# Pooling iterations moved into the loop of the retention merge

### What is the reference?

```python
proj = x @ w_in[l]
u_pool, r_q, r_k, r_v, r_g, xa_q, gate_logits = jnp.split(proj, split_points, axis=-1)
y_pool = multiscale_pool(u_pool, w_pool_grp[l], pool_scale[l])   # causal means over 2, 4, 8, 16 tokens,
                                                                 # minus u; then a 128x128 matmul per group
...
g = jax.nn.sigmoid(gate_logits.astype(jnp.float32)).astype(x.dtype).reshape(B, S, N_BRANCHES, D_MODEL)
merged = (g[:, :, 0] * (y_pool @ w_br_pool[l])
          + g[:, :, 1] * (y_ret @ w_br_ret[l])
          + g[:, :, 2] * (y_xa @ w_br_xa[l]))
```

### What does the change do?

The loop of the pooling stage becomes a function `pool_iter(i)`, and the retention merge calls it through a hook after its 2nd, 4th, ... 32nd iteration. Its instructions are the same and in the same order. The barrier between the two stages falls away; one stands behind both. YP gets its own memory (the retention merge still reads Z), and the 16-column halo projection of each group uses PSUM bank 7 in place of bank 0.

```diff
-            def merge_branch(yT, ykeys, nkc, gta, gtb, wlist, first):
+            def merge_branch(yT, ykeys, nkc, gta, gtb, wlist, first, hook=None):
...
+                        if hook is not None:
+                            hook(it - 1)
+
...
+            YP = acc_bf16(48512, 4 * T).rearrange("p (k t) -> p k t", k=4)
...
+            def pool_iter(i):
+                gi, g = i // NG, i % NG
+                b = i % 2
+                P.op("pe", [lambda e, k=k: e.matmul(bank(4 + b), lhsT=wpv[:, k, gi * 128:(gi + 1) * 128],
+                                                    rhs=xT[:, k, g * 512:(g + 1) * 512], start=(k == 0), stop=(k == 7)) for k in range(8)],
+                     reads=wp_k + XT_ALL[g * 4:(g + 1) * 4], writes=[f"B{4 + b}"])
+                if g == 0:
+                    hb = 7 - b
...
+                P.op("act", lambda e: e.copy(out=ub[0][:, 16:UW], in_=bank(4 + b)), reads=[f"B{4 + b}"], writes=["ub0m"])
...
+                for s_ in range(gi + 1):
...
+                P.op("pe", lambda e: e.matmul(bank(6 + b), lhsT=wgrp_b[:, gi, :], rhs=pooled, start=True, stop=True),
+                     reads=["wgrp_b", "pooled"], writes=[f"B{6 + b}"])
...
+            def pool_hook(it):
+                if it % 2 == 1:
+                    pool_iter(it // 2)
 
             YT_KEYS = [f"yT{t}" for t in range(NT)]
-            merge_branch(Z, YT_KEYS, 8, "gt1a", "gt1b", ["wbr0", "wbr1"], True)
+            merge_branch(Z, YT_KEYS, 8, "gt1a", "gt1b", ["wbr0", "wbr1"], True, hook=pool_hook)
             for nm in ("gt1a", "gt1b", "wbr0", "wbr1"):
                 W.release(nm)
             P.barrier()
             _stop(3)
 
...
-            YP = Z
...
-            for gi in range(4):
-                for g in range(NG):
...
```

More of the change, by code:

```diff
@@ L717, in merge_branch @@
                                  reads=[f"tmpm{b}", mk], writes=[mk])
+                        if hook is not None:
+                            hook(it - 1)
+            UW = 16 + 512
+            ub = [acc_f32(40960 + i * 2176, UW) for i in range(3)]
+            pooled = acc_bf16(47488, 512)
+            YP = acc_bf16(48512, 4 * T).rearrange("p (k t) -> p k t", k=4)
+            wp_s, wp_k = W.get("wpool")
+            wpv = wp_s[:].rearrange("p (k n) -> p k n", k=8)
+            WINS = (2, 4, 8, 16)
@@ new lines, in pool_iter @@
+            def pool_iter(i):
[6 more added lines that the diff above has]
+                    hb = 7 - b
+                    P.op("pe", [lambda e, k=k: e.matmul(bank(hb)[:, 0:16], lhsT=wpv[:, k, gi * 128:(gi + 1) * 128], rhs=xTh[:, k, :],
+                                                        start=(k == 0), stop=(k == 7)) for k in range(8)],
+                         reads=wp_k + ["xTh"], writes=[f"B{hb}"])
+                    P.op("act", lambda e: e.copy(out=ub[0][:, 0:16], in_=bank(hb)[:, 0:16]), reads=[f"B{hb}"], writes=["ub0h"])
+                P.op("act", lambda e: e.copy(out=ub[0][:, 16:UW], in_=bank(4 + b)), reads=[f"B{4 + b}"], writes=["ub0m"])
+                cur = 0
+                for s_ in range(gi + 1):
+                    sh = 1 << s_
+                    nxt = 1 if cur != 1 else 2
+                    P.op("dve", lambda e, cur=cur, nxt=nxt, sh=sh: e.tensor_tensor(out=ub[nxt][:, sh:UW], in0=ub[cur][:, sh:UW],
+                                                                                  in1=ub[cur][:, 0:UW - sh], op=ALU.add),
+                         reads=["ub0m", "ub0h", f"ubs{cur}"], writes=[f"ubs{nxt}"])
+                    cur = nxt
+                w = WINS[gi]
+                P.op("dve", lambda e, cur=cur: e.scalar_tensor_tensor(out=pooled, in0=ub[cur][:, 16:UW], scalar=float(1.0 / w),
+                                                                      in1=ub[0][:, 16:UW], op0=ALU.mult, op1=ALU.subtract),
+                     reads=[f"ubs{cur}", "ub0m"], writes=["pooled"])
+                if g == 0:
+                    P.op("dve", lambda e, cur=cur: e.tensor_tensor(out=ub[cur][:, 16:32], in0=ub[cur][:, 16:32], in1=invcnt[:, gi, :], op=ALU.mult),
+                         reads=[f"ubs{cur}", "invcnt", "pooled"], writes=[f"ubs{cur}"])
+                    P.op("dve", lambda e, cur=cur: e.tensor_tensor(out=pooled[:, 0:16], in0=ub[cur][:, 16:32], in1=ub[0][:, 16:32], op=ALU.subtract),
+                         reads=[f"ubs{cur}", "ub0m"], writes=["pooled"])
+                if g < NG - 1:
+                    P.op("act", lambda e: e.copy(out=ub[0][:, 0:16], in_=ub[0][:, UW - 16:UW]), reads=["ub0m"], writes=["ub0h"])
+                P.op("pe", lambda e: e.matmul(bank(6 + b), lhsT=wgrp_b[:, gi, :], rhs=pooled, start=True, stop=True),
+                     reads=["wgrp_b", "pooled"], writes=[f"B{6 + b}"])
+                P.op("act", lambda e: e.activation(out=YP[:, gi, g * 512:(g + 1) * 512], in_=bank(6 + b), func=AF.Identity,
+                                                   scale=pscale[:, gi:gi + 1]),
+                     reads=[f"B{6 + b}", "pscale"], writes=[f"yp{gi}_{g}"])
@@ L724, in build_program @@
             _stop(3)
-            UW = 16 + 512
-            ub = [acc_f32(40960 + i * 2176, UW) for i in range(3)]
-            pooled = acc_bf16(47488, 512)
-            YP = Z
[L730 to L733, removed]
-            for gi in range(4):
-                for g in range(NG):
[L736 to L770, removed]
```

### What does the profiler show before the change?

The page is one execution under the profiler, slowest core; times in us unless marked ns, Lnnn a source line. Parts: engine busy times, 40 slices in busy tenths (PEclk is TensorE's granted clock), DMA queues, the critical chain, the costliest instruction groups (busy, mean ns, idle before and its releaser), DMA issues.

```text
span 2993.7 us, 30964 instructions; the slowest of 8 cores (2974.1 to 2993.7 us)
## 1 busy us (share of the span) xinstructions
PE 2276.6 (76%) x10832; PEld 1041.7 (35%) x10832; DVE 1446.8 (48%) x1996; ACT 663.8 (22%) x1023; POOL 98.6 (3%) x122
## 2 busy tenths in 40 slices
PE   1377556556955957934449999999999999999952
PEld 0233223223422422412224444444444444444410
DVE  3243343343223401344446666666666666666666
ACT  2333333332121234123231111111111111111132
POOL 0000000000000000000000000000000000000000
PEclk9999788778976978966769999999999999999975
DMA  8500000006020131121022233321333223332011
GB/s 158 169 1 1 1 1 1 1 1 85 15 42 14 32 53 15 28 51 35 29 50 35 30 43 43 43 36 29 43 43 43 36 29 43 43 43 36 8 49 63
DMA packets 110502, 113.45 MB, mean 38 GB/s; under 512 B 5264, under 2 KB 91920, under 8 KB 110352
## 3 DMA queue, kind: packets, MB, share of 16 engines
q0 software_dynamic: 97120, 73.41, 17.7%
q1 hardware_dynamic: 13232, 38.07, 4.1%
HBM read 176.48 MB, written 8.39 MB: 62 GB/s over the span
## 4 chain that ended last, share of the span: by engine, by line
PE 68%; DVE 12%; ACT 9%; issue 6%; DMA 4%; SPq 0%; DVEq 0%; ACTq 0%
PE pb L1060 15%; PE pb L1065 14%; PE pb L1080 14%; PE pb L497 6%; PE pb L702 6%; PE pb L705 4%; PE pb L909 2%; PE pb L738 2%; PE pb L814 1%; DMA ACC<-x_own 1%; DMA ACC<-x_prev 1%; DVE ACC L751 1%; DVE ACC L640 1%; ACT M L512 1%; DVE ACC L644 1%
## 5 line engine op out<-in xcount | busy, mean ns | idle before, releaser
L1083 DVE SCALAR_TENSOR_TENSOR ACC<-pb,gates,ACC 128x1024 f32<-128x1024 f32 x512 | 657.0, 1283 | 334.6 <-PE pb L1080 325.9
L1080 PE MATMUL pb<-ring,M 128*128 128x512 bf16 x2048 | 533.4, 384 | 70.6 <-DVE M L1067 37.9
L1060 PE MATMUL pb<-A,ring 128*128 128x512 bf16 x2048 | 488.1, 382 | 10.5 <-DVE gates L993 10.5
L1065 PE MATMUL pb<-A,ring 128*128 128x512 bf16 x2048 | 486.9, 381 | 0.0
L1062 ACT ACTIVATE M<-pb 128x512 f32<-128x512 f32 x256 | 152.8, 597 | 1141.2 <-PE pb L1060 1141.2
L1080 PEld LDWEIGHTS pb<-ring,M 128*128 128x128 bf16 x2048 | 200.6, 98 | 319.6 <-issue 82.5
L1060 PEld LDWEIGHTS pb<-A,ring 128*128 128x128 bf16 x2048 | 201.2, 98 | 255.4 <-issue 16.2
L1065 PEld LDWEIGHTS pb<-A,ring 128*128 128x128 bf16 x2048 | 201.3, 98 | 245.3 <-issue 6.4
L1067 DVE TENSOR_TENSOR M<-pb,M 128x512 bf16<-128x512 f32 x256 | 176.9, 691 | 152.4 <-PE pb L1065 146.1
L497 PE MATMUL pb<-ring,A 128*128 128x512 bf16 x768 | 196.8, 416 | 0.0
L702 PE MATMUL pb<-A,ring 128*128 128x512 bf16 x768 | 186.3, 387 | 2.4 <-ACT ACC L652 1.5
(11 more groups left out here) (185 smaller groups left out, 1690.8 us busy)
## 6 DMA issues: line engine op xcount, KB each, us to landing
ring<-w_exp_gate POOLq DMA_DIRECT2D x32, 512.0 KB, 7.7
ring<-w_exp_up POOLq DMA_DIRECT2D x32, 512.0 KB, 9.6
ring<-w_exp_down POOLq DMA_DIRECT2D x32, 512.0 KB, 5.4
ring<-w_in POOLq DMA_DIRECT2D x14, 1024.0 KB, 15.0
ACC<-x_prev SPq DMA_DIRECT2D x16, 512.0 KB, 4.4
ACC<-x_own SPq DMA_DIRECT2D x16, 512.0 KB, 4.3
UN<-x_own SPq DMA_DIRECT2D x16, 512.0 KB, 3.6
y_out<-UN SPq DMA_DIRECT2D x16, 512.0 KB, 2.6
```

The costliest lines, as they stand in the source:

```text
L1060: P.op("pe", [lambda e, k=k, fc=fc: e.matmul(bank(fc), lhsT=guv[:, k, fc * 128:(fc + 1) * 128], rhs=x1T[:, k, cols], start=(k == 0), stop= ...
L1065: P.op("pe", [lambda e, k=k, fc=fc: e.matmul(bank(2 + fc), lhsT=guv[:, k, 256 + fc * 128:256 + (fc + 1) * 128], rhs=x1T[:, k, cols], start ...
L1080: fl.append(lambda e, hf=hf, fc=fc: e.matmul(PB[pb][:, hf * 512:(hf + 1) * 512], lhsT=hT[sb_][:, fc, tt * 128:(tt + 1) * 128], rhs=dv[:, f ...
L1083: P.op("dve", lambda e: e.scalar_tensor_tensor(out=ACC[:, t, :], in0=PB[pb][:], scalar=gates[:, t, ei:ei + 1], in1=ACC[:, t, :], op0=ALU.m ...
```

### What were the times without the change?

| what | value |
|---|---|
| time, median of 3 runs | 2994.49 us (2994.43 to 3042.45) |
| the profiled execution | 2995.9 us, span of its slowest core 2993.7 us |
| spans of the 8 cores | 2974.1 to 2993.7 us, mean granted clock 0.896 to 0.901 |
| TensorE matmuls busy | 2276.6 us (76%) |
| VectorE busy | 1446.8 us (48%) |
| ScalarE busy | 663.8 us (22%) |
| chain that ended last | PE 68%, DVE 12%, ACT 9%, issue 6%, DMA 4% |
| load of `w_br_pool` (the pooling merge's weights) | issued at 828.27 us, 8.6 us to landing |

### What was expected?

TensorE's instruction order was taken to set the time where the change acts. Waits 0, barrier 0 and clock 0 to -10 us, likeliest -3 us, gave 2,991 us, with a range of 2,980 to 3,003 us.

### What happened to the run time?

Run time stayed within half a per cent, up by 0.16%.

The changed kernel takes 2,999.72 us against 2,996.75 us, medians of 42 runs each; the ratio is 1.0016 with a 95% interval of [1.001, 1.0022].

What follows compares the result with a forecast made beforehand.

Steps and rivals of the forecast that it cites:

- the sign: Whole kernel: a small gain, likeliest -3 us, all from the clock; chance 0.94 for within 2%.
- The waits stay nearly whole, only spread: At the pooling group matmul: TensorE's 66 us of waits stay nearly whole, spread over the merge; counted as 0.
- The barrier saves nothing: Between retention merge and pooling: the barrier of about 1 us now stands elsewhere; counted as 0.
- The clock gives 0 to 10 us, likeliest 3: Pooling projections run fast, first merge matmuls behind each wait run slow instead: 0 to -10 us, likeliest -3 us.
- A wait of 2.6 us after a long busy stretch: At the group matmul: a few waits of only 2.7 us may pass without a fall of the clock.
- A slow stretch was priced at one eight: Behind each wait: eight matmuls take 3.62 us against 1.89 us, costing 1.7 us, about 27 us for 16 iterations.
- The other side: Merge matmuls: each wait spans two slow stretches, another 27 us, about 3,020 us; 0.03 for slower by over 2%.

### Why was the prediction nearly right on the time and wrong on the sign?

**Main cause.** The change moves the pooling work, but not the point at which TensorE has to stop. In TensorE's order the group matmul stands right behind its projection and ahead of the next merge matmuls, and it needs the end of ScalarE's copy and VectorE's adds. So TensorE waits 63.5 us there after the change, and waited 66.0 us before. With the group matmul alone issued one merge iteration later, those waits fell to 14.4 us, the two stages took 163 us in place of 241, and the kernel took 0.9759 [0.9738, 0.978] of the time before (2,921.69 us in the profiled run). VectorE (63 of 241 us busy) and ScalarE (44 us) had room for pooling beside the merge: with the group matmul later they did the same work, 63 and 43 us, within 163 us. The order kept TensorE from using that room. The Trainium skill's page "PSUM — Partial Sum Buffer" states under "Engine vs sequencer instructions" that matmuls start and complete in program order. The trace agrees: TensorE idles 4.96 us at a group matmul although the merge matmuls behind it need nothing from it.

**"The waits stay nearly whole, only spread": right.** The forecast was 66 us, the measurement 63.5 us. The sum counted the difference as 0; it was -2.5 us.

**"The barrier saves nothing": right.** The wait of 1.1 us ahead of the pooling stage became one of 1.0 us ahead of the pooling merge. With all pooling iterations put back behind the merge, and the new memory and the missing barrier kept, the two stages took 237.5 to 237.9 us, as before.

**"The clock gives 0 to 10 us, likeliest 3": the step that failed.** Its first half was right: the projections, 52.6 us busy at the mostly halved clock, became 30.2 us. What they gained, the merge matmuls lost, and more: the gate matmuls went from 62.0 to 84.7 us and the branch matmuls from 60.5 to 66.2 us. The term is +5.4 us, not -3 us. With the waits' -2.5 us that makes +2.9 us, against 2.7 us measured over the two stages; the rest of the kernel's 3 to 7 us lies outside them, and its cause stays open. That the forecast of 2,991 us still came within 9 us of 2,999.72 us is partly luck: what the projections gained and the gate matmuls lost nearly cancel, and the waits gave back 2.5 us that the sum had not counted. Two assumptions were wrong.

- A wait of 2.6 us after a long busy stretch was expected to pass sometimes without a fall of the clock. Before the change, one of the 16 had: behind a wait of 2.69 us the next eight took 1.89 us, on every core. After it, none of the 16 did: the eight gate matmuls behind each took 3.02 to 3.62 us against 1.89 us, and 3.36 and 3.02 us behind the shortest waits of 2.61 us.
- A slow stretch was priced at one eight, 1.7 us. Before, the next wait came right behind those eight projections, and part of the slow time passed while TensorE idled anyway: one late wait of 5.1 us had a granted clock of 0.50 from end to end. Over the pooling stage, a mean clock of 0.66, with levels of 1 and 0.5, is 2 x (1 - 0.66) = 68% of 125 us, or 85 us at the low level, and only 59 us of the stage were busy. After, merge matmuls follow without a break, and the slow stretch runs on into them: behind 8 of the 16 waits the eight branch matmuls that come second were slow in part too, 2.14 to 2.98 us. Over both stages the time at the low level even fell, from 86 us (mean clock 0.82 of 238 us) to 77 us (0.84 of 241 us), but more of it lay on matmuls.

That this is the clock, and that it comes from the idling, was shown by filling the waits with matmuls whose result is overwritten: every eight behind a wait was back at 1.89 us, the granted clock of the stretch went from 0.84 to 0.99 (2.4 GHz nearly throughout), and the kernel took 2,971.27 us, with the chain of copy and adds unchanged. The Trainium skill's "TensorE: Matmul & The Clock Gate" describes under "HAM oscillation — how this bites in real kernels" a loop that waits in every pass and so starts every pass at the low clock, paying for each wait again. The traces agree, for 15 of 16 waits before and all 16 after, with the cost at whatever stands behind them; here it was paid behind waits of 2.61 us too, shorter than those of that loop (about 3 to 5 us).

**The other side** was named with its mechanism (merge matmuls slow behind the waits), but priced as sixteen more slow eights and 27 us; the second slow stretch measured 5.7 us in all.

### What carries over to other kernels?

Where an engine works in program order, as TensorE did here, interleaving two loops hides a wait only if the consumer of the slow chain moves too: issue the producer, then independent matmuls for at least as long as the chain lasts, and only then the consumer. Check in the chain of waits that the wait has gone rather than moved, and look at the instructions behind each wait, since they pay for the clock that fell in it or just behind it. Where nothing useful can be put into a wait, count the clock as a price of its own beside the wait: here 28 us on 63.5 us.

### What was not expected of the hardware?

Behind waits as short as 2.61 us, with 10.4 us of unbroken matmuls ahead of them, the next 3 us of matmuls ran mostly at 1.2 GHz: the granted clock was still 1.00 in such a wait and 0.54 in the 3.15 us behind it. With the group matmul one merge iteration later even a wait of 2.20 us was followed by slow matmuls, while waits of 1.51 us were not. The length of the wait alone does not decide it: before the change, one of 2.69 us passed without a fall, and so did one of 3.07 us with all pooling iterations put back behind the merge (1.89 us for the next eight). In this order, the kernel after, the one with the later group matmul, the kernel before:

```profile
754.93 0.38 PE L761 MATMUL pb<-ACC,wgrp_b 128*128 128x512 bf16 x1 [2.61 <-DVE ACC L751]
755.15 3.36 PE L702 MATMUL pb<-A,ring 128*128 128x512 bf16 x8
```

```profile
846.14 0.38 PE L765 MATMUL pb<-ACC,wgrp_b 128*128 128x512 bf16 x1 [2.20 <-DVE ACC L757]
846.36 2.68 PE L702 MATMUL pb<-A,ring 128*128 128x512 bf16 x8
848.83 2.83 PE L705 MATMUL pb<-ACC,ring 128*128 128x512 bf16 x8
```

```profile
841.77 0.38 PE L766 MATMUL pb<-ACC,wgrp_b 128*128 128x512 bf16 x1 [2.69 <-DVE ACC L756]
841.99 1.89 PE L738 MATMUL pb<-A,ring 128*128 128x512 bf16 x8
```

What these versions do ahead of the waits differs; which part of it decides was not tested. Adding 268 matmuls of no use, 60 us busy, shortened the changed kernel by 28 us.
